# Attention's transposes and value products, one by one instead of six in a row

### What is the reference?

```python
s = jnp.einsum('bqhd,bqnhd->bhqn', q_r, k_r).astype(jnp.float32) * scale + bias[None]
p = jax.nn.softmax(s, axis=-1).astype(v.dtype)
return jnp.einsum('bhqn,bqnhd->bqhd', p, v_r)
```

### Which lines change?

For each head of a tile, one transpose of tile `t` and one block of the value product of tile `t - 1` now alternate. The instructions and their number are the same; each wait stands ahead of the first block of its head, and each semaphore is raised by the last block of its head, as before.

```diff
-                def transposed(j):
-                    pe.wait_ge(p_ready, hp * 20 + (j + 1))
-                    if j >= 2:
-                        pe.wait_ge(p_copied, hp * 20 + (j - 1))
-                    for k in range(TILES[j // 2][1]):
-                        op = pe.transpose(bank(2 + j % 2, P, first=P * k), p_sb[j % P_SLOTS][:, P * k:P * k + P],
-                                          ident[:, :])
-                    op.then_inc(p_tr, 1)
-
-                def attend(j):
+                def transposed(j, k):
+                    if k == 0:
+                        pe.wait_ge(p_ready, hp * 20 + (j + 1))
+                        if j >= 2:
+                            pe.wait_ge(p_copied, hp * 20 + (j - 1))
+                    op = pe.transpose(bank(2 + j % 2, P, first=P * k), p_sb[j % P_SLOTS][:, P * k:P * k + P],
+                                      ident[:, :])
+                    if k == TILES[j // 2][1] - 1:
+                        op.then_inc(p_tr, 1)
+
+                def attend(j, k):
                     t, hh = j // 2, j % 2
                     first, blocks, _ = TILES[t]
                     cols = slice(DH * hh, DH * hh + DH)
-                    pe.wait_ge(p_copied, hp * 20 + (j + 1))
-                    if t >= 2:
-                        pe.wait_ge(o_out, hp * NT + t)
-                    product(bank(t % 2, P, cols),
-                            [(v_tok[:, first + k, cols], pT[j % 4][:, k, :]) for k in range(blocks)])\
-                        .then_inc(pv_done, 1)
+                    if k == 0:
+                        pe.wait_ge(p_copied, hp * 20 + (j + 1))
+                        if t >= 2:
+                            pe.wait_ge(o_out, hp * NT + t)
+                    op = pe.matmul(bank(t % 2, P, cols), v_tok[:, first + k, cols], pT[j % 4][:, k, :],
+                                   start=k == 0, stop=k == blocks - 1)
+                    if k == blocks - 1:
+                        op.then_inc(pv_done, 1)
...
-                    for j in (2 * t, 2 * t + 1):
-                        transposed(j)
-                    if t >= 1:
-                        for j in (2 * t - 2, 2 * t - 1):
-                            attend(j)
-                for j in (18, 19):
-                    attend(j)
+                    for hh in range(2):
+                        for k in range(3):
+                            if k < TILES[t][1]:
+                                transposed(2 * t + hh, k)
+                            if t >= 1 and k < TILES[t - 1][1]:
+                                attend(2 * t - 2 + hh, k)
+                for hh in range(2):
+                    for k in range(TILES[NT - 1][1]):
+                        attend(2 * NT - 2 + hh, k)
```

### What did one profiled run look like?

One profiled execution on the slowest core, in us unless ns is written; L12 is line 12 of the kernel. 1 busy time (PEld: TensorE's weight loads), 2 busy tenths in 40 slices (PEclk: granted clock), 3 DMA queues, 4 the chain that ended last, 5 costly groups with the idle time before them and its releaser, 6 DMA issues.

```text
span 2505.8 us, 43148 instructions
## 1 busy us (share of the span) xinstructions
PE 2380.1 (95%) x17474; PEld 2072.3 (83%) x17474; DVE 1528.0 (61%) x2030; ACT 1258.9 (50%) x1805; POOL 384.2 (15%) x233
## 2 busy tenths in 40 slices
PE   7999999999999894699999999999999999999997
PEld 6876667677776783599999999999999999999996
DVE  5423443210101535588878888878888878887884
ACT  5024443200000211367667767767767766776773
POOL 1122212112110002002202211210220220220210
PEclk9999999999999997799999999999999999999998
DMA  9210111010110633379789889879988978988982
GB/s 205 44 43 21 29 29 35 12 46 25 48 27 8 227 125 139 126 267 331 266 289 313 287 275 312 294 260 304 310 275 294 316 264 277 330 278 287 309 280 78
DMA packets 348015, 481.43 MB, mean 192 GB/s; under 512 B 31634, under 2 KB 204329, under 8 KB 347856
## 3 DMA queue, kind: packets, MB, share of 16 engines
q1 hardware_dynamic: 340288, 453.74, 54.1%
q0 software_dynamic: 7568, 25.44, 4.9%
HBM read 453.78 MB, written 25.36 MB: 191 GB/s over the span
## 4 chain that ended last, share of the span: by engine, by line
PE 93%; DVE 4%; issue 1%; ACT 1%; DMA 0%; POOL 0%; DVEq 0%; SPq 0%; POOLq 0%
PE ps L1749 37%; PE ps L1448 25%; PE ps L1752 17%; PE ps L1672 4%; PE ps L1475 2%; PE ps L1606 1%; PE ps L1739 1%; PE ps L1740 1%; PE ps L1567 1%; DVE p_sb L1180 1%; PE ps L1788 1%; PE ps L1789 1%; DVE onaT L1192 0%; DVE top_i L1331 0%; DVE aff L1333 0%
## 5 line engine op out<-in xcount | busy, mean ns | idle before, releaser
L495 DVE TENSOR_TENSOR w_lo<-raw,w_hi 128x2048 bf16<-128x2048 f32 x380 | 867.9, 2287 | 179.3 <-ACT w_hi L958 178.9
L1749 PE MATMUL ps<-x_hl,w_hi 128*128 128x320 f32 x4096 | 728.2, 320 | 5.7 <-issue 5.7
L958 ACT ACTIVATE w_hi<-raw 128x2048 fp32r<-128x2048 f32 x384 | 731.3, 1905 | 0.1
L1749 PEld LDWEIGHTS ps<-x_hl,w_hi 128*128 128x128 f32 x4096 | 606.3, 189 | 6.2 <-issue 5.9
L1752 PE MATMUL ps<-x_b,w_lo 128*128 128x160 bf16 x4096 | 372.9, 234 | 0.0
L1749 PE MATMUL ps<-act_hl,w_hi 128*128 128x320 f32 x2048 | 348.4, 322 | 1.1 <-DVE act_hl L1394 1.1
L1752 PEld LDWEIGHTS ps<-x_b,w_lo 128*128 128x128 bf16 x4096 | 271.3, 98 | 52.5 <-issue 0.2
L1749 PEld LDWEIGHTS ps<-act_hl,w_hi 128*128 128x128 f32 x2048 | 310.6, 193 | 3.1 <-DVE act_hl L1394 1.3
L803 POOL DMA_INDIRECT y_out<-ye_p,idx_scatter x16 | 82.8, 5175 | 1112.9 <-DVE ye_s L1409 1046.6
L977 ACT ACTIVATE lows<-ps 128x320 f32<-128x320 f32 x256 | 111.9, 437 | 197.3 <-PE ps L1752 197.3
L931 ACT ACTIVATE sig<-ps 128x512 f32<-128x512 f32 (+1 forms) x48 | 25.3, 526 | 317.4 <-PE ps L1448 317.4
(11 more groups left out here) (206 smaller groups left out, 2581.4 us busy)
## 6 DMA issues: line engine op xcount, KB each, us to landing
raw<-in_w_g SPq DMA_DIRECT2D x64, 2048.0 KB, 9.3
raw<-in_w_u SPq DMA_DIRECT2D x64, 2048.0 KB, 9.9
raw<-in_w_d SPq DMA_DIRECT2D x64, 2048.0 KB, 11.5
m_raw<-in_w_in SPq DMA_DIRECT2D x16, 512.0 KB, 5.2
h_raw<-in_w_in SPq DMA_DIRECT2D x12, 512.0 KB, 4.0
x_in<-in_x SPq DMA_DIRECT2D x10, 512.0 KB, 4.5
x_res<-in_x SPq DMA_DIRECT2D x10, 512.0 KB, 4.1
y_out<-x SPq DMA_DIRECT2D x10, 512.0 KB, 2.9
```

The lines of the kernel that those rows point to most:

```text
L495: engine.tensor_tensor(unit(w_lo, v), raw_half(v), unit(w_hi, v).bitcast(F32), ALU.subtract)\
L958: act.activation(unit(w_hi, w), raw_half(w), ACT.Copy).then_inc(hi_ready, 1)
L1749: pe.matmul(out, unit(w_hi, v)[:, k, cols], hl[:, k, :, :].rearrange("p a n -> p (a n)"), start=k == 0, stop=False)
```

### What were the times without the change?

| what | value |
|---|---|
| time, median of 3 (lowest to highest) | 2507.72 us (2503.01 to 2511.85) |
| the profiled execution: its time, its span | 2507.67 us, 2505.8 us |
| TensorE busy in the span | 2380.1 us (95%) |
| share of TensorE in the chain that ended last | 93% |
| transposes of the softmax blocks (L1606), records | 208 |
| value products (`ps<-pT,v_tok`), records | 416 |
| TensorE busy, 193 to 210 us of the span (tiles of the first pass) | 15.27 of 17.00 us |
| VectorE, ScalarE busy in the same stretch | 12.19, 11.76 us |
| granted TensorE clock in the same stretch | 1.00 |

### Did it help?

The kernel now needs 2.2% more time.

| what | before | after |
|---|---|---|
| time, median (lowest to highest), 4 executions each | 2509.78 us (2503.01 to 2512.06) | 2564.59 us (2560.63 to 2565.37) |
| ratio, 95% interval | | 1.022 (1.0196 to 1.0244) |
| span of the profiled execution | 2505.8 us | 2558.8 us |

The change makes the kernel 54.8 us slower. All of it lies in the attention loop: behind it, the 1945 us from 560 us on before and from 613 us on after hold the same work, TensorE busy for 1863.54 and 1863.34 us.

What follows compares the result with a forecast made beforehand. The prediction took TensorE and VectorE taking turns, through eviction, normalisation, transposes and value products, to bound the attention tiles. Added switches at 50 to 59 us less 8 us of wait gave about +45 us: 2553 us, between 2515 and 2580.

Steps and rivals of the forecast that it cites:

- All that transposes and products take lies on the path: In 36 of the 40 attention tiles, TensorE's transposes and value products lie on the path, about 3.2 us a tile.
- A switch costs 0.17 to 0.2 us, and there are 296 more, 50 to 59 us: Between transposes and value products, the array runs empty before weights of another shape: 368 switches replace 72, costing 50 to 59 us.
- The wait for the second head's softmax block goes, 8 us: Between the two heads' transposes, value products fill the 0.22 us wait in 36 tiles, saving 8 us.
- The rival, that the pauses belong to the waits ahead of each kind: At the switches, the 0.17 us belongs to waits, not shape; alternating costs nothing, about 2497 us; chance of faster 0.13.

### Why was the prediction right, and what it had mis-sized?

The prediction said 2553 us, 45 us more than before, with a range of 2515 to 2580 us. The kernel took 2564.59 us, 54.8 us more.

The main cause is the one that was forecast: TensorE pauses, here for about 0.16 us, when weights of another shape (the value products' 128 x 64 behind the transposes' 128 x 128, or the other way) go into the array, and the change raises the number of such switches from 72 to 368. With the alternation kept and the value products widened to 128 x 128 weights (half of the attention output left out), the pauses vanished and the kernel took 2511.19 us against 2510.38 us of the kernel before. With the transposes turned into ordinary matmuls and the shapes kept, the pauses stayed and it took 2585.25 us (one execution; each such transpose is also one record longer). The Trainium skill, "TensorEngine Tiling (Array Packing)", Key Properties, says that a change of the tiling mode drains TensorE; the traces of the attention loop agree, and put about 0.16 us on it.

Point by point:

- *All that transposes and products take lies on the path.* Right: a tile's turn grew from 3.21 to 4.87 us, and the time behind the attention loop did not change.
- *A switch costs 0.17 to 0.2 us, and there are 296 more, 50 to 59 us.* Right in kind, a little too high. A pair of one transpose (one load of weights) and one block of a product (two loads) takes 0.62 us with its two switches. Without switches it would be about 0.30 us: one transpose at 0.11 us and two product loads at 0.10 us, from start to start inside rows of one kind (ten transposes in 1.11 us, six loads of one half in 0.63 us, the last of each 0.14 us long). That leaves 0.16 us a switch, or 296 x 0.16 = 47 us.
- *The wait for the second head's softmax block goes, 8 us.* Right that it goes: 72 waits of the transposes' loads became 36. With one shape for all weights, where switches cost nothing, the new order was 5.4 us faster than the old one (2511.19 against 2516.58 us).
- *The rival, that the pauses belong to the waits ahead of each kind, 2497 us.* Wrong: after the change they stand ahead of transposes in the middle of a head, where the code has no wait.
- *The term that was left out.* The prediction took the instructions as the same work in any order. But in the kernel before, the weight loads of the two heads' products overlapped, in the two halves of the array's columns. With both heads put into one half, the old order took 2522.81 us against 2511.12 us: twelve loads took 1.28 us a tile in place of 0.90 us. The change puts a transpose between the heads' products and so gives up nearly all of these 11.7 us. The Trainium skill says on the same page and in the same list that different tiles of the array can load and multiply in parallel; this pair of runs agrees, with 0.38 us a tile.
- *A second term left out.* The granted clock now falls to its lower level (1.2 GHz) at the end of all four passes over the head pairs; in the profiled execution of the kernel before it fell in the last pass only. In the first pass the last tile's four pairs took 1.03 us each in place of 0.62 us, and the 48 projection matmuls behind took 12.0 us in place of 11.1 us: 4 x 0.41 + 0.9 = 2.5 us. In the second and third pass the clock was low for about half as long, so that the three falls more are worth an estimated 2.5 + 1.25 + 1.25 = 5 us. With the transposes as ordinary matmuls the pauses were there and the clock stayed at 1.00 in the whole attention loop: why it falls is open.

The sum by these sizes is 47 + 11.7 - 5.4 + 5 = 58 us, or 56 us with the wait at 8 us, against 54.8 us measured; the price of a switch was read from one tile and the clock's from one pass, so it closes no better than that. At full clock, one tile of three blocks gives the same: ten more switches, the lost overlap and the hidden wait are 10 x 0.16 + 0.38 - 0.22 = 1.76 us, and its turn grew by 1.66 us. That the forecast of 45 us came within 10 us of the measured time was in part luck: it left out two terms of about 17 us together, and put the switches some 6 us too high. A version between the two orders checks it without the clock, which did not fall in its attention loop: with each head's transposes together and its products behind them, there are 72 more switches, the overlap is lost and the wait hidden, so 72 x 0.16 + 11.7 - 8 = 15.2 us (17.8 us with the wait at 5.4 us), and it took 2525.14 us, 14.8 us more than before.

### What carries over to other kernels?

Where a change of the weights' shape shows a pause, as 128 x 128 against 128 x 64 in fp32 did here, instructions on TensorE are best kept in long rows of one shape: look in the timeline of the weight loads for a short idle spell with no releaser at the place where the shape changes, and multiply it by the switches that a new order makes. Products for two heads of 64 columns are worth keeping side by side, since they can share the array. To fill a wait by mixing two kinds of work, first give them one shape: then the mixing here was worth 5.4 us, and otherwise it cost ten times that.

### What did the runs show of the hardware that was not expected?

Loads of 128 x 64 weights into the two halves of the columns overlapped: the 416 loads, 139 ns each, covered 29.5 us with the heads in two halves and 44.4 us in one. The Trainium skill, "TensorE: Matmul & The Clock Gate", Part 3, lets weight loads overlap running matmuls only where the row groups differ; here all loads use all 128 rows, and the halves of the columns were enough to shorten the row.

The number of columns alone does not make a switch. In the expert stage of the kernel before, a transpose with 128 x 32 weights has its load 0.06 us behind the load of a 128 x 128 transpose, and a 128 x 128 product follows 0.11 us later, with no pause. What sets it apart from the value products was not tried.

In the kernel after, the granted clock fell at the end of every pass. At 0.50 in the last tile of the first pass, TensorE had just waited 0.99 us for the normalisation, as it had before the tile ahead, and behind those lay only single pairs with a pause at each switch. The kernel before waited as long there (0.99 and 1.03 us) with the clock at 1.00. In two of four executions of the new order with both heads in one half of the columns the mean clock was 0.963 and 0.964 in place of 0.971, and the profiled one of these stayed at 0.50 from 485 to 530 us, through most of a pass of such pairs.
